# Two modulation columns by one-column matmuls between the attention steps

## The edit

Columns 6 and 7 are computed by one-column matmuls in the attention steps, as columns 0 and 1 are at the start: in each of the 16 steps one tile of each column, 16 matmuls a tile, accumulated in one column of PSUM bank 7. DVE adds the bias to all 32 columns in one operation behind the last attention step. The products, sums and reductions in the gates are gone, as is ScalarE's wait for `pooled` ahead of the gates. The host lays the weights of the two columns out as column tiles.

```diff
 # TensorE
+        def mod_columns(c):
+            if c == 0:
+                _, before = K.bank(("modc",), 7)
+                e.wait_ge(*K.empty(before))
+            for n, i in enumerate(ADA_MIX):
+                t = cols(take(("ada", i, c)))
+                for kc in range(16):
+                    o = e.matmul(banks[7][:, 16 * n + c:16 * n + c + 1], t[:, kc, :], sc[:, kc:kc + 1], start=kc == 0, stop=kc == 15)
+                o.then_inc(*up("ada", (i, c)))
+                give(("ada", i, c), "ada", (i, c))
...
             scores(v, n)
             for unit in USTEP[i]:
                 pool_in(*unit)
+            mod_columns(i)
             if i:
                 weighted((i - 1) // 8, (i - 1) % 8)
...
-                if m >= 2 and mm == 0:
-                    ada_sum(ADA_MIX[(mp - 1) // 4], (mp - 1) % 4, 7, accb2)
...
-                        ada_at(ADA2[m, tb, w])
...
-        ada_sum(ADA_MIX[1], 3, 7, accb2)
 # ScalarE, in the gates
-                        for w in (2 * i, 2 * i + 1):
-                            micro = ADA2[2 * mp + mm, tb, w]
-                            ada_at(micro, ada_before(ADA_MIX, micro), acc2, prod2)
-
-        e.wait_ge(*at("pooled", 7))
 # DVE, behind the last attention step
+        e.wait_ge(*at("ada", (7, NCH - 1)))
+        e.tensor_tensor(out=mod[:, 96:128], in0=banks[7][:, 0:32], in1=bada[:, 96:128], op=ALU.add).then_inc(*up("mod", (6, 3)))
+        K.empties(("modc",), "mod", (6, 3))
+        e.wait_ge(*at("mod", (6, 3)))
+        e.scalar_tensor_tensor(out=a_v[2], in0=mod[:, 112:128], scalar=1.0, in1=gs_v[2],
+                               op0=ALU.add, op1=ALU.mult).then_inc(*up("mod", (7, 3)))
...
-                if mp and mm == 0:
-                    mods(ADA_MIX[(mp - 1) // 4], (mp - 1) % 4)
...
-        mods(ADA_MIX[1], 3)
 # GpSimd, in the attention steps
+            for k in ADA_MIX:
+                load(("rel", ("ada", k, i)))
 # GpSimd, in the gates
-                for tb in range(2):
-                    for w in range(4):
-                        micro = ADA2[2 * mp + mm, tb, w]
-                        ada_at(micro, ada_before(ADA_MIX, micro), acc2, accb2, prod2)
```

More of the change, by code:

```diff
@@ L262, in build_program @@
     rstd = tmpC
-    acc2 = tmpC[:, 0:512].rearrange("p (a b) -> p a b", a=4)
-    prod2 = [tmpC[:, 512:1024].rearrange("p (a b) -> p a b", a=4), xT[:, 0:4, 0:128]]
-    accb2 = hT[:, 0:4, 0:128]
     e_t = [tmpA[:, 0:512], tmpA[:, 512:1024]]
@@ L336, in ada_before @@
         return (i, q - 1) if q else (mods[n - 1], 3) if n else None
-    ADA2 = {}
-    todo = micros(ADA_MIX)
-    for m in range(NCH):
-        for tb in range(2):
-            for w in range(4):
-                ADA2[m, tb, w] = todo.pop(0)
     def down_units(t):
@@ L1818, in col_tiles, with quarters @@
         return np.ascontiguousarray(w.reshape(k // 128, 128, n // 128, 128).transpose(2, 1, 0, 3).reshape(n // 128, 128, k))
+    def quarters(w):
+        n = w.shape[1] // D
+        return w.reshape(4, 4, 128, n, 4, 512).transpose(3, 4, 0, 2, 1, 5).reshape(n * NCH, 128, D)
     shared = {
@@ L1822, in _host_layout @@
         "bias_tab": np.ascontiguousarray(bias_tab.reshape(128, 4096)),
-        "w_ada": np.concatenate([col_tiles(w_ada[:, 0:2 * D]),
-                                 w_ada[:, 2 * D:].reshape(4, 4, 128, 7, 4, 512).transpose(3, 4, 0, 2, 1, 5).reshape(7 * NCH, 128, D)]),
+        "w_ada": np.concatenate([col_tiles(w_ada[:, 0:2 * D]), quarters(w_ada[:, 2 * D:6 * D]),
+                                 col_tiles(w_ada[:, 6 * D:8 * D]), quarters(w_ada[:, 8 * D:])]),
         "w_q": col_tiles(w_in[:, 1024:2048][:, order]),
```

## The computation

```python
mod = (silu(c) @ w_ada + b_ada).reshape(9, 2048)      # w_ada: 2048 x 18432
h = rms_norm(x, g_ffn1) * (1 + mod[1]) + mod[0]
x = x + 0.5 * mod[2] * swiglu(h, w_ffn1_gu, w_ffn1_down)   # d_ff = 5632

h = rms_norm(x, g_mix) * (1 + mod[4]) + mod[3]
u_pool, q, k, v, ga, gb = split(h @ w_in)             # 1024, 1024, 128, 128, 2048, 2048
y_pool = multiscale_pool(u_pool, pool_mix, pool_scale) @ w_pool_up
y_attn = sliding_window_attention(q, k, v, ...) @ w_attn_up
x = x + mod[5] * ((sigmoid(ga) * y_pool + sigmoid(gb) * y_attn) @ w_o)

h = rms_norm(x, g_ffn2) * (1 + mod[7]) + mod[6]       # the two columns of the change
x = x + 0.5 * mod[8] * swiglu(h, w_ffn2_gu, w_ffn2_down)
```

## Where the time went without the edit

| | |
|---|---|
| time, median of 3 (lowest to highest) | 2802.37 us (2800.9 to 2803.44) |
| the profiled execution: time | 2798.14 us |
| its span on the slowest core (all: 2781.4 to 2796.6) | 2796.6 us |
| TensorE matmuls busy | 2513.5 us (90%) |
| VectorE (DVE) busy | 1541.5 us (55%) |
| ScalarE (ACT) busy | 879.9 us (31%) |
| GpSimd (POOL) busy | 882.7 us (32%) |
| mean granted TensorE clock | 0.970 |
| share of TensorE in the chain that ended last | 79% |

### One profiled run, no edit

How to read it: one execution, slowest core, us unless ns; L and a number is a source line. 1 busy time by engine, 2 the same in 40 slices (tenths; PEclk the granted TensorE clock), 3 DMA queues, 4 the chain that set the end, 5 groups by cost and what they waited for, 6 DMA issues and landing times.

```text
span 2796.6 us, 46108 instructions; the slowest of 8 cores (2781.4 to 2796.6 us)
## 1 busy us (share of the span) xinstructions
PE 2513.5 (90%) x14787; PEld 1391.0 (50%) x14787; DVE 1541.5 (55%) x2397; ACT 879.9 (31%) x1575; POOL 882.7 (32%) x964
## 2 busy tenths in 40 slices
PE   0478999999999999997598888978899999999999
PEld 0256677777777775453243333433344444444444
DVE  0265766666666663535624444316566666666666
ACT  1355244444444332654432222225211111111110
POOL 1148355555555530024443333550000000000000
PEclk9889999999999999998799999999999999999999
DMA  9978677787777773431255444663445445445443
GB/s 207 172 129 140 110 114 120 121 122 122 120 117 118 122 117 61 73 68 28 42 87 91 91 91 91 113 120 62 73 86 91 76 83 91 78 81 91 80 79 136
DMA packets 76552, 280.48 MB, mean 100 GB/s; under 512 B 8608, under 2 KB 9248, under 8 KB 76064
## 3 DMA queue, kind: packets, MB, share of 16 engines
q0 software_dynamic: 71136, 257.46, 55.6%
q1 hardware_dynamic: 5184, 20.07, 2.1%
HBM read 526.53 MB, written 8.39 MB: 191 GB/s over the span
## 4 chain that ended last, share of the span: by engine, by line
PE 79%; DVE 5%; DMA 5%; issue 4%; ACT 3%; POOL 2%; another core or an unknown queue 1%; SPq 0%; DVEq 0%; POOLq 0%; ACTq 0%
PE ps L486 18%; PE ps L639 18%; PE ps L502 10%; PE ps L649 10%; PE ps L854 7%; PE ps L725 4%; PE ps L858 3%; PE ps L472 3%; DMA ring<-w_up 3%; PE ps L595 2%; DVE xT_s L1258 2%; DMA xT_s<-xT 1%; PE ps L447 1%; POOL acc L1644 1%
## 5 line engine op out<-in xcount | busy, mean ns | idle before, releaser
L1258 DVE SCALAR_TENSOR_TENSOR xT_s<-ps,der,xT_s 128x512 f32<-128x512 f32 (+2 forms) x1024 | 686.8, 685 | 348.7 <-PE ps L472 136.3
L1644 POOL TENSOR_TENSOR acc<-prod,acc 128x512 f32<-128x512 f32 x280 | 370.6, 1324 | 323.5 <-ACT prod L976 300.7
L649 PE MATMUL ps<-act,ring 128*128 128x512 bf16 x1408 | 336.5, 379 | 0.0
L502 PE MATMUL ps<-act,ring 128*128 128x384 bf16 x1728 | 329.9, 326 | 0.4
L486 PE MATMUL ps<-hT,ring 128*128 128x288 bf16 x2064 | 286.9, 286 | 15.3 <-DVE act L1342 13.9
L976 ACT ACTIVATE prod<-ring,scf 128x512 f32<-128x512 bf16 x300 | 211.0, 714 | 134.3 <-POOL acc L1644 75.4
L486 PEld LDWEIGHTS ps<-hT,ring 128*128 128x128 bf16 x2064 | 198.9, 98 | 85.1 <-issue 27.9
L854 PE MATMUL ps<-hT,ring 128*128 128x512 bf16 x1024 | 234.8, 383 | 4.3 <-ACT mixedT L1118 3.0
L639 PE MATMUL ps<-hT,ring 128*128 128x512 bf16 x1008 | 238.1, 379 | 0.0
L1304 DVE TENSOR_TENSOR f1h<-f1h,ps 128x288 f32<-128x288 f32 x258 | 115.4, 451 | 207.7 <-PE ps L486 197.3
L1631 POOL DMA_DIRECT2D ring<-w_f_down x88 | 46.8, 532 | 570.0 <-PE ps L639 481.6
(11 more groups left out here) (170 smaller groups left out, 3207.8 us busy)
## 6 DMA issues: line engine op xcount, KB each, us to landing
ring<-w_f_gu POOLq DMA_DIRECT2D x176, 512.0 KB, 6.7
ring<-w_ada POOLq DMA_DIRECT2D x144, 512.0 KB, 8.3
ring<-w_f_down POOLq DMA_DIRECT2D x88, 512.0 KB, 5.4
xT_s<-xT SPq DMA_DIRECT2D x16, 576.0 KB, 42.8
ring<-w_ga POOLq DMA_DIRECT2D x16, 512.0 KB, 11.9
ring<-w_up POOLq DMA_DIRECT2D x16, 512.0 KB, 7.7
ring<-w_gb POOLq DMA_DIRECT2D x16, 512.0 KB, 7.4
ring<-w_o POOLq DMA_DIRECT2D x16, 512.0 KB, 7.1
```

What stands on the lines that cost most here:

```text
L502: o = e.matmul(banks[b][:, 0:384], tile[:, 512 * jj + 128 * (m % 4):512 * jj + 128 * (m % 4) + 128], act[(GD * (t // 4) + jj) % 8][:, b0:b ...
L649: o = e.matmul(banks[b], tiles["d"][:, 512 * jj + 128 * (m % 4):512 * jj + 128 * (m % 4) + 128], act2[(GD * g + jj) % 8][:, tb * 512:tb * ...
L1258: e.scalar_tensor_tensor(out=xT[:, m, b0:b1], in0=banks[b][:, 0:b1 - b0], scalar=gate_v[gate][:, m:m + 1], in1=xT[:, m, b0:b1], op0=ALU.mu ...
L1644: e.tensor_tensor(out=accb if kc == 15 else acc, in0=prod[kc % 2], in1=acc, op=ALU.add).then_inc(*up("acc", micro))
```

## Forecast, written ahead of the run

TensorE, interrupted by waits, was taken to set the pace from the gates through the output projection, needing 453 of 542 us. 2802 less 71 gained there plus 22 cost in attention gave 2753 us, range 2730 to 2784.

## On the chip

Faster: a run takes 3.1% less time than it did.

The changed kernel takes 2714.86 us (median of 4 runs, 2713.92 to 2717.91) against 2801.64 us before (median of 4), a ratio of 0.9692 with a 95% interval of 0.9675 to 0.9709: 87 us less. The forecast was 2753 us, with a range of 2730 to 2784. In some executions of a kernel the cores of one die have a lower granted clock and take longer; the ratios leave these out, and for the kernel with the sums put back, where two of four were such, the profiled execution is given in place of a median.

What follows compares the result with a forecast made beforehand.

Steps and rivals of the forecast that it cites:

- slots taken: Gates: without the columns' 32 weight tiles, the ring slots hold only the gates' own tiles; part of the 57.7 us.
- loads behind the sums: Gates: GpSimd, issuing loads in program order, no longer sits behind the sums; part of the 57.7 us.
- Together about 71 us: Gates to end of output projection: total gain from vanished waits, part of the longest w_o wait, and half the clock's share.
- 57.7 us of waits: Gates and output projection: waits for w_up, w_gb, the sums and the shorter w_o waits all go.
- 5 of the 11.3 us: Opening of the final projection, which needs six tiles at once: about 5 us of its 11.3 us wait goes.
- Half of the clock's share, 9 us: Gates and output projection: a steadier matmul stream brings back half of the time put down to clock 0.94, 9 us.
- Cost: 22 us: Attention: net cost of the 32 added groups of 16 one-column matmuls, after hiding and late tiles, 22 us.
- 18 were forecast: Attention: 32 groups of 16 one-column matmuls, at 0.56 us per sixteen, take 18 us.
- some 8 us would hide: Attention: some 8 us of added work hides in TensorE's 16.2 us wait for DVE just behind the new place.
- The 8 us for the waits on loads ahead of each group: Attention: a wait on a load before each added group raises the matmuls' 18 us to perhaps 26.
- the 4 for late tiles: Attention: weight tiles that arrive late may give 4 us back, adding to the cost.
- tiles landing one after another in attention for +83 us: Attention: 44 tiles at 5.3 us each take 233 us against 150, +83, giving 2832 us; slower had chance 0.05.

Runs made afterwards that it cites:

- the tiles in the ring: The changed kernel with 32 more weight tiles loaded through the ring in the gates, claimed and released at the old places, read by nobody; 2783.72 us.

## Afterwards

### Why the prediction was wrong

The direction was right, and so were the two mechanisms of the gain (slots taken, loads behind the sums) as far as they went; two terms of the sum were mis-sized, the gain in the gates too low by 20 us and the cost in attention too high by 17, so 38 us were missed.

The main cause of the gain of 87 us is that the waits of TensorE for weight tiles in the gates went: they and the waits for the columns' sums took 69 us before, and none is left on the slowest core; that stage fell from 546.8 to 455.8 us. A channel is one of the 16 blocks of 128 features in which the gates are computed. The loads had been late for two reasons, and the two make more together than apart. GpSimd issues every load in its program order, and before the change it had sums or other loads ahead of them that were done only near a channel's end (call this a hold); one wait of that kind in each channel, put into the changed kernel, cost 20 us. And the columns' 32 tiles went through the same 8 slots; in the order in which slots come free they cost 24 us. Tiles in the ring and the hold together cost 69 us. The sums on ScalarE and GpSimd were only one form of the hold: with the sums alone put back, the gates grew by 28 us. The bytes as such were no cause: the same 32 tiles loaded into a buffer beside the ring, each behind the gates' own loads, left no wait for a load on the slowest core. Where the same tiles stood ahead of them, behind the hold, the gates grew by 45.5 us instead of 21.5 with the hold alone: loads that are released together land one behind another, w_up after 7.2 us when it was first in the burst, 9.4 behind one tile and 12.2 behind two in the kernel before. That is part of why the two reasons make more together; how much was not isolated.

**"Together about 71 us" from the gates: measured 91.** The sum took 57.7 us of waits to vanish and added two small terms: 5 of the 11.3 us of the wait that opened the final projection, and half of what the clock seemed to cost. The waits all vanished, those 11.3 us with them. The step that six tiles at once would still be waited for overlooked that the change also empties the last channels: the columns' tiles stood in the order of loads until then. In the kernel before the last two tiles of w_o were loaded behind the last sum, 10 us before they were used. GpSimd, then TensorE, kernel before:

```profile
1874.98 1.09 POOL L1631 DMA_DIRECT2D ring<-w_o  x2 [1.65 <-issue]
```

```profile
1885.01 5.18 PE L472 MATMUL ps<-merged,ring 128*128 128x512 bf16 x15 [11.29 <-DMA ring<-w_o]
```

In the kernel after, its last load of w_o, in GpSimd's timeline, 6.1 us before the final projection begins, at 1801.72 us and without a wait:

```profile
1795.59 0.53 POOL L1629 DMA_DIRECT2D ring<-w_o  x1 [10.74 <-PE ps L855]
```

With the wait in each channel alone put into the changed kernel, 7.5 us of it came back.

**"Half of the clock's share, 9 us": measured the whole, and it was larger.** The stage shrank by 91 us where the waits were 69, so 22 us are not waiting itself. They are matmuls that took longer: TensorE was busy in the stage for 471.1 us before and for 449.2 after, 21.9 less, of which the eight reductions account for about 2 (0.24 us each). The 512 products with w_o took 376 to 634 ns each before, and all took 379 ns after. In six kernels with such waits (the one before, and five that put tiles, sums or a wait back) each microsecond of waiting lengthened the stage by 1.32 to 1.48 us on the slowest core, and by 1.16 to 1.62 over all cores. Four stretches show where the rest lies, first of the kernel before (length, busy us and matmuls of TensorE; the clock is the third number from the end), then of the one after:

```profile
1440.00:1540.00 100.00, 85.58 (x373) 36.80 (x371) 45.02 (x62) 20.10 (x33) 33.90 (x37) 0.91 0.52 90
1640.00:1740.00 100.00, 82.18 (x368) 35.71 (x366) 45.83 (x65) 20.67 (x34) 35.33 (x39) 0.93 0.53 98
```

```profile
1440.00:1540.00 100.00, 100.00 (x465) 45.38 (x464) 52.61 (x77) 8.96 (x15) 6.86 (x13) 1.00 0.41 70
1640.00:1740.00 100.00, 100.00 (x466) 45.30 (x464) 48.11 (x71) 9.55 (x16) 7.92 (x15) 1.00 0.45 78
```

With waits the granted clock is 0.91 and 0.93, which is 2.4 GHz with stretches of 1.2; without them it is 1.00. That the clock falls behind waits and rises as matmuls follow without gaps is what the Trainium skill says in "TensorE: Matmul & The Clock Gate", section "Part 1: The HAM clock gate": the throttled state is the default and activity releases it. This trace agrees, with clock 1.00 in each stretch that is busy for 100 of 100 us. But not every wait lowers it: from 1740 to 1840 us of the kernel before TensorE was busy for 91.0 of 100 us, and the granted clock was 1.00. That the whole surplus is the clock's was not shown by a run that changed the clock alone; the longer matmuls come with the lower clock and with the waits. The stage's bound was in the profile: at 465 matmuls in 100 us its 2106 need 453 us, and the measured 455.8 are nearly that. Where every interruption goes, that bound is the estimate.

**"Cost: 22 us" in attention: measured 5.** With the columns left out the kernel took 2710.2 us instead of 2714.9, and attention 150.0 us; with them 156.8, against 151.8 before. The matmuls were sized well enough: 512 of one column took 15.2 us, where 18 were forecast. That some 8 us would hide in the wait for DVE behind them was right: 7.5 did, and 1.7 more in a wait for DVE at the scores (16.7 to 15.0 us). Two additions were wrong. The 8 us for the waits on loads ahead of each group and the 4 for late tiles came to a single wait of 1.7 us; the queues were busy for 0.80 of the time at 134 GB/s and still in time. And nothing was set against it for the clock, which rose from 0.85 to 0.88 in the first 150 us of the stage (0.87 over the whole of it); the matmuls of the scores, of the weighted values with their sums and of the pooling mixer took about 2 us less together. The weighted sum of one of the last steps shows it, first before, then after: the same four matmuls took 1.07 us and then 0.63. In the two steps behind it they took 1.07 us in both kernels.

```profile
1370.38 1.07 PE L785 MATMUL ps<-xh,vS 128*64 128x512 bf16 x4 [2.94 <-DVE qa L1499]
```

```profile
1377.02 0.63 PE L775 MATMUL ps<-xh,vS 128*64 128x512 bf16 x4 [2.06 <-DVE qa L1494]
```

**The way to a slower kernel, tiles landing one after another in attention for +83 us,** did not come: with several loads under way the stage took them at 134 GB/s. Its 5.3 us a tile were also not the time of a load but TensorE's longest wait for one; that load took 12.2 us to land, behind two others.

**Left open.** The eight reductions on TensorE were not isolated. Their waits were 13.9 us before, and by an estimate at 1.32 us a microsecond 18 us would be theirs, which with the 69.5 us of the tiles in the ring makes 88 of the 91. ScalarE's wait for `pooled` ahead of the gates, which went as well, was not put back alone. Nor was the hold taken out of the kernel before. Its loads cannot simply be moved to another engine: they turn float32 into bfloat16, and the Trainium skill ("DMA: Bandwidth & Descriptors", section "SWDGE vs HWDGE vs iDMA") ties a cast in a DMA to loads from GpSimd. No run here tried it.

### What to carry to other kernels

An engine that issues loads in program order is part of the prefetch depth: look at what stands ahead of each load, and at when its slot came free, before blaming bandwidth; one wait ahead of the refills of each channel cost 20 us here. What is issued in one burst lands one after another, so the load that is needed first goes first. Where a change takes every interruption from a stretch, forecast it from the matmuls that it must run at the pace of an unbroken stretch, and not from the sum of its waits, which was too small by a quarter. Small matmuls that are put where TensorE already waits for another engine cost a third of their own time here, 5 us of 15.2.

### What the runs showed of the hardware

One-column matmuls with a new 128 x 128 weight each run in a stream at 29.7 ns apiece (15.2 us for 512), with the weight loads at 15.1 us in the same stretch. The timeline of TensorE in attention, kernel after:

```profile
1251.94 0.94 PE L797 MATMUL ps<-sc,ring 128*128 128x1 bf16 x32
```

The DMA engines at 0.63 to 0.73 of their time and 106 to 124 GB/s did not slow the matmuls at all: 465 in 100 us, as with 70 GB/s. Tiles of 512 KB in one burst landed one behind another: at one and the same place of the gates w_up took 5.0 us when issued alone, 7.2 us as the first of five, 9.4 behind one and 12.2 behind two. Two causes of late loads did not add up: 20 us and 24 us apart, 69 together. And the cost of late loads was not the same on all cores: with one wait in each channel added, the gates grew by 12 to 13 us on one of each two neighbouring cores and by 21 to 25 on the other; no run shows why.
